# Weight pieces as separate blocks in device memory, and the first panel in four equal pieces

## What was changed

`W` has one block per piece (`LOAD` is 1); a pair is still loaded by one transfer (`PAIR` is 2), which now reads two blocks. A single load reads one block as a whole. `P0` has four pieces of two 128-row blocks each, two of them ahead of `xa`. So `FIRST`, the number of pieces loaded singly at the start, is four instead of six, and the places that count pieces in the front follow.

```diff
-LOAD = 2
+LOAD, PAIR = 1, 2
-FIRST, SINGLES = 6, 12
-SMALL_FIRST = 4
+FIRST, SINGLES = 4, 12
+AHEAD_OF_A = 2
...
-            for k in range(SMALL_FIRST):
-                piece(f"P0.{k}", [k], N)
+            panel("P0", range(AHEAD_OF_A), end=False)
             order += ["XA_0", "XA_1"]
-            for k in range(SMALL_FIRST, KT, 2):
-                piece(f"P0.{SMALL_FIRST + (k - SMALL_FIRST) // 2}", [k, k + 1], N)
+            panel("P0", range(AHEAD_OF_A, 4), end=False)
             order += ["P0"]
...
-FIRST_STEPS = [("XT0", 0, 1), ("XT0", 1, 3), ("XT0", 2, 4), ("XT0", 3, 4), ("XA", 0, 5), ("XA", 1, 6)]
+FIRST_STEPS = [("XT0", 0, 0), ("XT0", 1, 0), ("XT0", 2, 0), ("XT0", 3, 2), ("XA", 0, 2), ("XA", 1, 3)]
...
-                sp.dma_start(buf[:, s:s + LOAD, 0:n], W[i, :, :, 0:n]).then_inc(w_loaded[pair], 16)
+                sp.dma_start(buf[:, s:s + PAIR, 0:n], W[h:h + PAIR, :, 0, 0:n].rearrange("a p n -> p a n")).then_inc(w_loaded[pair], 16)
...
-                sp.dma_start(buf[:, s, 0:n], W[h // LOAD, :, h % LOAD, 0:n]).then_inc(signal, 16)
+                sp.dma_start(buf[:, s, 0:n], W[h, :, 0, 0:n]).then_inc(signal, 16)
...
-                if h == SMALL_FIRST - 1:
+                if h == AHEAD_OF_A:
                     sp.dma_start(xa[0:CHUNK, :], xa_d).then_inc(xa_in, 16)
...
-            for i in range(FIRST // LOAD, 5):
+            for i in range(FIRST // PAIR, 4):
                 load(i)
             sp.dma_start(memT[:], memT_d).then_inc(mem_in, 16)
-            for i in range(5, 10):
+            for i in range(4, 9):
                 load(i)
```

More of the change, by code:

```diff
@@ L187 @@
 assert SPLITS == NAMES[:N_SPLIT]
-LAST_OF = {"P0.5": "A0", "P1.3": "A1", "M0.3": "M0_1", "MK.1": "MK_1", "MV.1": "MV_1", **ENDS_WIDE}
+LAST_OF = {"P0.3": "A0", "P1.3": "A1", "M0.3": "M0_1", "MK.1": "MK_1", "MV.1": "MV_1", **ENDS_WIDE}
 ENDS = {n: LAST_OF.get(n, n.split(".")[0]) for n in NAMES
@@ L193 @@
 NTH_USED = {n: i + 1 for i, n in enumerate(n for n in NAMES if n not in ENDS)}
[L194 to L199, removed]
+assert NP % PAIR == 0 and RAW % PAIR == 0 and SINGLES % PAIR == 0 and FIRST % PAIR == 0
+RING = RAW // PAIR
+WIDER = PIECES["UP0_2.0"][0] // PAIR
+LATE = (N_SPLIT + RAW + PAIR) // PAIR
 LATE_PAIRS = 7
@@ L205, in ring_of_pairs @@
     table, unused, oldest = [], list(range(RING)), 0
-    for i in range(NP // LOAD):
+    for i in range(NP // PAIR):
         if i == WIDER:
@@ L227, in raw_slot @@
 def raw_slot(h):
-    return raw_pair(h // LOAD)[0] * LOAD + h % LOAD
+    return raw_pair(h // PAIR)[0] * PAIR + h % PAIR
 def nth_load(i):
-    return sum(raw_pair(j)[0] == raw_pair(i)[0] for j in range(FIRST // LOAD, i + 1))
-FIRST_STEPS = [("XT0", 0, 1), ("XT0", 1, 3), ("XT0", 2, 4), ("XT0", 3, 4), ("XA", 0, 5), ("XA", 1, 6)]
+    return sum(raw_pair(j)[0] == raw_pair(i)[0] for j in range(FIRST // PAIR, i + 1))
+FIRST_STEPS = [("XT0", 0, 0), ("XT0", 1, 0), ("XT0", 2, 0), ("XT0", 3, 2), ("XA", 0, 2), ("XA", 1, 3)]
 C_MIX = [0, 8]
@@ L286, in sem @@
             return ctx.enter_context(nc.semaphore(name))
-        w_raw = sb("w_raw", [P, RAW + LOAD, PIECE])
+        w_raw = sb("w_raw", [P, RAW + PAIR, PIECE])
         x = sb("x", [P, D])
@@ L303, in build @@
         early = w_raw[:, RAW:, :].rearrange("p a b -> p (a b)")
-        assert R_BQ + GROUPS * P <= LOAD * PIECE
+        assert R_BQ + GROUPS * P <= PAIR * PIECE
         ln_rows = early[:, 0:R_BQ]
@@ L337, in build @@
         hid1 = sb("hid1", [P, FT, CHUNK])
-        w_raw_late = sb("w_raw_late", [P, LATE_PAIRS * LOAD, PIECE])
+        w_raw_late = sb("w_raw_late", [P, LATE_PAIRS * PAIR, PIECE])
         class Area:
@@ L469, in raw_place @@
         def raw_place(slot):
-            return (w_raw, slot) if slot < RAW + LOAD else (w_raw_late, slot - RAW - LOAD)
+            return (w_raw, slot) if slot < RAW + PAIR else (w_raw_late, slot - RAW - PAIR)
         class Splits:
@@ L513, in wait_loaded @@
             elif h < NP - SINGLES:
-                i = h // LOAD
+                i = h // PAIR
                 eng.wait_ge(w_loaded[raw_pair(i)[0]], 16 * nth_load(i))
@@ L534, in load @@
             def load(i):
-                h = LOAD * i
-                n = max(len(ks) * cols_ for _, ks, cols_ in (PIECES[NAMES[h + e]] for e in range(LOAD)))
+                h = PAIR * i
+                n = max(len(ks) * cols_ for _, ks, cols_ in (PIECES[NAMES[h + e]] for e in range(PAIR)))
                 pair, old = raw_pair(i)
                 if old >= 0:
-                    wait_free(LOAD * (old + 1) - 1)
+                    wait_free(PAIR * (old + 1) - 1)
                 elif i == WIDER:
@@ L546, in load @@
                     sp.wait_ge(turn_done, TURN["DN0_1"] + 1)
-                buf, s = raw_place(pair * LOAD)
-                sp.dma_start(buf[:, s:s + LOAD, 0:n], W[i, :, :, 0:n]).then_inc(w_loaded[pair], 16)
+                buf, s = raw_place(pair * PAIR)
+                sp.dma_start(buf[:, s:s + PAIR, 0:n], W[h:h + PAIR, :, 0, 0:n].rearrange("a p n -> p a n")).then_inc(w_loaded[pair], 16)
             def load_single(h, signal):
@@ L573, in _ @@
             sp.dma_start(ws_a, v3(ws_d[:, GROUPS * P:], GROUPS)).then_inc(ws_in, 16)
-            for i in range(10, (NP - SINGLES) // LOAD):
+            for i in range(9, (NP - SINGLES) // PAIR):
                 load(i)
@@ L577, in _ @@
                 h = NP - SINGLES + i
-                wait_free(raw_pair(h // LOAD)[1] * LOAD + h % LOAD)
+                wait_free(raw_pair(h // PAIR)[1] * PAIR + h % PAIR)
                 load_single(h, w_single[FIRST + i])
@@ L664, in _ @@
             act.wait_ge(x_in, 16)
-            splits.upto(7)
+            splits.upto(5)
             mean_square(ms, x[:], sq)
-            splits.upto(8)
+            splits.upto(6)
             act.wait_ge(x_squared, 1)
             root(ms, ms, 1.0 / D)
-            splits.upto(10)
+            splits.upto(8)
             act.wait_ge(xa_in, 16)
@@ L1325, in for_a @@
                     used(ins, name)
-                pieces_first = pieces[0:SMALL_FIRST] if i == 0 else None
+                pieces_first = pieces[0:AHEAD_OF_A] if i == 0 else None
                 together = [pieces_first] if i == 0 else []
-                for some in together + [[n] for n in pieces[0 if i else SMALL_FIRST:]]:
+                for some in together + [[n] for n in pieces[0 if i else AHEAD_OF_A:]]:
                     for name in some:
```

## The computation

```python
for i in range(2):
    h = rms_norm(x, ln_mix[i])
    proj = h @ (a_w_in if i == 0 else b_w_in)          # P0..P3, or Q0, Q1, KV
    tok = gmlp_spatial_gating(...) if i == 0 else swa_gqa_sinks(...)
    cross = memory_cross_attention(xq, mem, ln_mem[i], w_mem_kv[i], ...)   # M0, or MK, MV
    x = x + concat([tok, cross]) @ w_out               # OUT
    h = rms_norm(x, ln_mlp[i])
    x = x + square(relu(h @ w_up[i])) @ w_down[i]      # UP, DN
```

## The kernel as it stood

| | us |
|---|---|
| median of 3 runs (309.77 to 310.63) | 310.18 |
| the profiled execution, slowest core | 308.99 |
| its span, core 2, from first to last instruction | 307.1 |
| spans of the eight cores | 301.7 to 307.1 |
| PE / DVE / ACT busy in the span | 270.8 / 171.9 / 156.6 |
| bytes over the span | 96.66 MB, mean 315 GB/s |

### Profiler output for the unedited kernel

One profiled execution on the slowest core, in us unless ns is written; L12 is line 12 of the kernel. 1 busy time (PEld: TensorE's weight loads), 2 busy tenths in 40 slices (PEclk: granted clock), 3 DMA queues, 4 the chain that ended last, 5 costly groups with the idle time before them and its releaser, 6 DMA issues.

```text
span 307.1 us, 3488 instructions; the slowest of 8 cores (301.7 to 307.1 us)
## 1 busy us (share of the span) xinstructions
PE 270.8 (88%) x1273; PEld 175.8 (57%) x1273; DVE 171.9 (56%) x278; ACT 156.6 (51%) x246; POOL 1.5 (1%) x7
## 2 busy tenths in 40 slices
PE   4799999898999999999999999987999999655562
PEld 4368668566788888888888845963333333111110
DVE  0689999989799999996999215264011000000001
ACT  2599982866798888899987033483100000000000
POOL 0000000000000000010000000000000000000000
PEclk9999999999999999999999999999999999999999
DMA  7999999999989999999999999999999999999951
GB/s 130 329 332 328 339 312 347 335 343 299 333 281 284 316 348 343 340 343 344 344 323 355 340 314 343 349 330 348 340 351 330 352 342 336 308 311 299 302 218 35
DMA packets 16080, 96.66 MB, mean 315 GB/s; under 512 B 1920, under 2 KB 2432, under 8 KB 5824
## 3 DMA queue, kind: packets, MB, share of 16 engines
q1 hardware_dynamic: 16064, 96.45, 95.1%
HBM read 96.18 MB, written 0.26 MB: 314 GB/s over the span
## 4 chain that ended last, share of the span: by engine, by line
PE 52%; DMA 24%; DVE 14%; SPq 4%; issue 2%; ACT 1%; DVEq 0%; ACTq 0%
DMA w_raw<-in_W 17%; PE bank L1272 11%; PE bank L1236 11%; PE bank L1238 10%; PE bank L1237 10%; DMA w_raw_late<-in_W 7%; DVE w_lo L521 4%; PE bank L1550 3%; SPq L554 2%; PE bank L1524 2%; PE bank L1482 1%; DVE hid_lo L885 1%; DVE work L975 1%; DVE work L981 1%; DVE small L902 1%
## 5 line engine op out<-in xcount | busy, mean ns | idle before, releaser
L521 DVE TENSOR_TENSOR w_lo<-w_raw,w_hi 128x1024 fp32r<-128x1024 f32 (+1 forms) x92 | 106.0, 1195 | 5.9 <-ACT w_hi L623 5.6
L623 ACT ACTIVATE w_hi<-w_raw 128x1024 fp32r<-128x1024 f32 (+1 forms) x92 | 92.7, 1040 | 11.2 <-PE bank L1238 8.2
L1236 PE MATMUL bank<-w_hi,xg_hi 128*128 128x512 f32 (+1 forms) x96 | 38.0, 396 | 2.0 <-DVE w_lo L521 1.6
L1236 PE MATMUL bank<-w_hi,hid_hi 128*128 128x512 f32 x96 | 38.5, 401 | 0.7 <-issue 0.6
L1238 PE MATMUL bank<-w_lo,hid_hi 128*128 128x512 f32 x96 | 37.5, 390 | 0.0
L1237 PE MATMUL bank<-w_hi,hid_lo 128*128 128x512 f32 x96 | 37.5, 390 | 0.0
L1237 PE MATMUL bank<-w_hi,xg_lo 128*128 128x512 f32 (+1 forms) x96 | 36.6, 382 | 0.0
L1238 PE MATMUL bank<-w_lo,xg_hi 128*128 128x512 f32 (+1 forms) x96 | 36.6, 381 | 0.0
L1272 PE MATMUL bank<-w_raw,hid 128*64 128x512 f32 x72 | 17.4, 601 | 13.8 <-DMA w_raw<-in_W 13.8
L1201 DVE SCALAR_TENSOR_TENSOR x<-bank,small,x 128x256 f32<-128x256 f32 x2 | 0.9, 480 | 47.5 <-PE bank L1272 47.5
L1272 PE MATMUL bank<-w_raw,xg 128*64 128x512 f32 x104 | 23.4, 596 | 0.0
(11 more groups left out here) (218 smaller groups left out, 293.3 us busy)
## 6 DMA issues: line engine op xcount, KB each, us to landing
w_raw<-in_W SPq DMA_DIRECT2D x65, 1024.0 KB, 14.2
w_raw_late<-in_W SPq DMA_DIRECT2D x14, 1024.0 KB, 24.5
w_raw<-in_W SPq DMA_DIRECT2D x8, 512.0 KB, 30.7
w_raw_late<-in_W SPq DMA_DIRECT2D x6, 512.0 KB, 22.0
w_raw<-in_W SPq DMA_DIRECT2D x2, 768.0 KB, 12.4
w_raw<-in_W SPq DMA_DIRECT2D x4, 256.0 KB, 8.3
memT<-in_memT_d SPq DMA_DIRECT2D x1, 1024.0 KB, 16.2
w_raw<-in_rows_d SPq DMA_DIRECT2D x1, 768.0 KB, 27.8
```

The lines of the kernel that those rows point to most:

```text
L521: eng.tensor_tensor(part(w_lo, h % SPLIT, name), part(w_raw, raw_slot(h), name), part(w_hi, h % SPLIT, name).bitcast(F32), ALU.subtract).t ...
L623: act.activation(part(w_hi, h % SPLIT, name), part(w_raw, raw_slot(h), name), ACT.Copy).then_inc(w_hi_done, 1)
L1236: pe.matmul(o, hi, wh, start=start, stop=False)
```

## Expected

The prediction took the transfers to bound the kernel: 18.5 us for the pairs' shorter runs, halved to 9 to 10 us, less 1 to 2 us disappearing between 60 and 100 us, left 8 us, so 318 us, range 308 to 329 us.

## Timing with the edit

Slower: a run takes 1.1% more time than it did.

The changed kernel takes 313.43 us, the kernel before beside it 310.24 us. The ratio is 1.0112, with a 95% interval of 1.0087 to 1.0138: slower by about 3.5 us. The forecast was 318 us.

What follows compares the result with a forecast made beforehand.

Steps and rivals of the forecast that it cites:

- The transfers bound the kernel, and the shorter runs slow them: 180 to 240 us: 16 DMA engines always at work at 342 GB/s; pairs' 8 KB runs become two of 4 KB.
- The price of a run: All pair loads, 84.4 MB: 4 KB runs cost 50.1 us per MB against 46.6, 18.5 us more, halved to 9 to 10.
- What disappears before the end: Between 60 and 100 us, DMA engines only 95% busy as VectorE frees the ring late: 1 to 2 us of loss vanish.
- The front, given nothing: Kernel's start: four loads instead of six save perhaps a microsecond of ScalarE and VectorE work, nothing at the end.
- The way to the other side: Twelve end singles: half-block stepping is slow, not run length; pairs free, 1.4 us gained, 308.8 us; faster by over 0.3%: 0.25.

## Review

### Why the prediction had the direction right and the size wrong

The change was forecast to slow the kernel from 310 to 318 us, because each pair of pieces would be read in runs of 4 KB instead of 8 KB. It took 313.4 us, 1.1% more than before (ratio 1.0112, 1.0087 to 1.0138).

**The transfers bound the kernel, and the shorter runs slow them: right.** The main cause of the loss is the length of the pairs' runs. The kernel before with its pairs' runs cut to 4 KB, and nothing else changed, took 312.3 us against 309.3 (ratio 1.0097, 1.0068 to 1.0127); with 2 KB it took 321.1 us (1.0393). Runs of 4 KB that lay 256 bytes apart were as slow as runs from two blocks 512 KB apart (328.2 and 328.0 GB/s from 100 to 180 us), so it is not the distance.

The Trainium skill, "DMA: Bandwidth & Descriptors", section "Bandwidth", under "Why small descriptors are slow (HBM only)", gives one mechanism for such a price: a fixed overhead of about 3 cycles per packet beside one cycle per 32 bytes. As an estimate from that page alone, with each run taken as one packet, 4 KB runs would cost 1.2% more than 8 KB runs and 2 KB runs 3.5% more. The traces agree in direction and show more: from 100 to 240 us, averaged over the eight cores, the engine time per MB (the time of 16 engines, times their busy share, over the MB moved) rose from 47.17 to 47.95 us (1.7%) and to 51.04 us (8.2%).

**The price of a run: here the prediction failed.** It took the price from the single loads at the kernel's end, 50.1 us of engine time per MB against 46.6 us in the middle, made 18.5 us of it, and halved that to 9 to 10 us without a measurement for the half. In the middle, over eight cores, 4 KB runs in the pairs alone cost 0.78 us per MB more (47.95 against 47.17), or, over the 84.4 MB of all pairs and 16 engines, 84.4 x 0.78 / 16 = 4.1 us; the whole change cost 1.05 us per MB, or 5.5 us. The sample was bad in two ways. It was one core's: in that stretch, 283 to 295 us, the eight cores of the kernel before lie between 46.3 and 54.7 us per MB, so that the difference sought, about 1 us, drowns. And it was a tail, in which single loads drain: the mean of the eight cores there, 50.4 us, is also dearer than the 48.22 us that 4 KB runs cost in the middle of the changed kernel. The one core's 50.1 us lay near that mean, so it was the tail that misled; why the tail is dearer stays open. A middle window with 4 KB runs did not exist in the kernel before, so the forecast had no clean sample of the price.

**What disappears before the end: the right place, and about the right size.** The forecast let 1 to 2 us vanish between 60 and 100 us, where VectorE frees the buffers late and the transfers do not set the pace. The rates, averaged over the eight cores, show how much did. Between 20 and 60 us and between 100 and 270 us the kernel with 4 KB runs alone falls behind by (331.1 - 323.2) x 40 + (337.4 - 331.4) x 80 + (339.0 - 332.8) x 60 + (339.8 - 331.6) x 30 GB/s x us = 1.41 MB. Between 60 and 100 us it falls behind by only 0.11 MB; at the 7 GB/s of the stretches beside it, it would have been 0.28 MB, so, as an estimate, this stretch spared it 0.17 MB, or 0.5 us. Worked out in the same way, the changed kernel falls behind by 0.01 MB there instead of 0.39, so it was spared about 1.2 us. Outside these stretches the kernel with 4 KB runs moves a little more than the kernel before: 0.07 MB in the first 20 us, and from 270 to 285 us, where the kernel before drops to 315.6 GB/s, 0.24 MB. The balance is 1.21 MB, at 330 GB/s 3.7 us. The mean span grew by just that, from 304.9 to 308.6 us, over cores on dies whose four cores all kept a mean granted clock over 0.97; the time of the slowest core grew by 3.0 us. Of the whole change's 5.5 us, 3.5 us reached the end.

**The front, given nothing: about 1 us, not settled.** With a block for every piece but the first panel in its six pieces, the ratio was 1.0097, hardly under the whole change's 1.0112, and the two intervals overlap. The mean spans of cores on dies at full clock, as above, all within one set of runs, point to a small cost: the new front alone took 306.7 us against 305.6 of the kernel before, 1.1 us more, and with 4 KB runs the new front took 310.1 us against 308.1 with the old one, 2.0 us more, each difference with a standard error of about 0.5 us. How the front would do it stays open.

**The way to the other side,** a gain of 1.4 us from singles that read whole blocks, is not settled either. By the ratios it did not show: with a block for every piece, whole blocks for the singles too, and the old front, the ratio was 1.0097, as with the pairs' shorter runs alone and the old stepping. By the mean spans the first lost 2.5 us against the kernel before beside it (308.1 and 305.6 us) and the second 3.7 us (308.6 and 304.9 us), 1.2 us apart with a standard error of 0.4 us. If both hints hold, the front's cost and this gain nearly cancel, and it is partly luck that the whole change lost so nearly what the shorter runs lose alone.

### What to carry to other kernels

When the DMA engines are busy all the time, a layout that halves the contiguous run of the big loads is paid for in rate, even at 4 KB: here 8 KB runs cut to 4 KB cost 1.0% of the kernel's time, and cut to 2 KB 3.9%. So keep in one block what one transfer loads. Take the price of a transfer's shape from a steady stretch and from all cores, not from one core's tail, and let it count only where the transfers are the limit.

### What was not expected of the hardware

Shorter runs hold up the queue that issues the loads. SyncE's issues of the kernel before with its pairs in 2 KB runs, core 4 (start us, us, what, count):

```profile
8.23 1.81 SPq L553 DMA_DIRECT2D w_raw<-in_W  x2
10.09 1.18 SPq L572 DMA_DIRECT2D memT<-in_memT_d  x1
11.31 19.37 SPq L553 DMA_DIRECT2D w_raw<-in_W  x5
30.72 2.89 SPq L576 DMA_DIRECT2D w_raw<-in_rows_d  x1
```

The five pairs behind `memT` take 19.37 us, of which 2.9 us are waits for a buffer to come free. In the changed kernel they take 12.47 us, with no such wait (core 2), and in the kernel before 5.55 us, of which 3.5 us are such waits (core 2). The issues ran far enough ahead that the DMA engines still had work: averaged over the cores they were 0.90 to 0.91 busy in the first 20 us of all three kernels, and 0.99 to 1.01 from 20 to 60 us.

TensorE can run at half its pace while its granted clock is recorded as 1.00. In the changed kernel it waited 1.55 us on core 2 for the first split piece, and then began its 512-column products 0.43 us apart, which is the 1.2 GHz level (chain, core 2):

```profile
12.68 0.43 PE bank L1235
13.10 0.43 PE bank L1236
13.53 0.43 PE bank L1234
```

In the kernel before the second and third product of a piece began 0.24 us apart on that core, but on its core 0 they too began 0.43 us apart. About nine products went by at the lower pace on core 2 of the changed kernel. It was so on four of that kernel's cores, 0, 2, 3 and 6; the other four had waited about as long, 1.54 or 1.55 us, and went on mostly 0.23 us apart, so the wait alone does not decide it. Whether it cost anything is open. Averaged over the eight cores, a product of the gate that follows began at 61.0 us in the changed kernel and at 61.2 us in the kernel before. But in this one execution of the changed kernel the four cores at the lower pace began it at 61.2 to 62.5 us and ended after 308.9 to 311.2 us, the other four at 59.4 to 60.6 and after 307.1 to 308.4 us. In the kernel before, the two cores with most of that pace, 0 and 3, ended after 305.3 and 305.0 us, amid the others' 301.7 to 307.1 us.
